# Four key pages regrouped and one modulation product reordered in a decoder step

## What was changed

Blocks 6 to 9 have two pages ahead of them instead of three; blocks 10 to 13 keep three. So 128 pages are left for the attention, and round 31, which had none, has four. The product of the late modulation an0 is made first in SAMPLE, ahead of the score of the new token (`s_new`), rather than after the low-rank products of the samples and the two steps of the maximum. The wait for the bias row stands now between the weight products and the bias products. In the round of PSUM banks an0 comes first.

```diff
-Z_PAGES = [96 + 2 * _m + max(0, _m - 6) for _m in range(MS + 1)]
+Z_PAGES = [96 + 2 * _m + max(0, _m - 10) for _m in range(MS + 1)]
...
-    ring("s_new", "max_t", "max_b", "an0", "an1", *[f"dec{c}" for c in range(NC)], "sum_b", *[f"iclr{c}" for c in range(NC)])
+    ring("an0", "s_new", "max_t", "max_b", "an1", *[f"dec{c}" for c in range(NC)], "sum_b", *[f"iclr{c}" for c in range(NC)])
...
                 if bias is not None:
                     scale = bias // 2 == 2
+                    pe.wait_ge(bmod_in[bias % 2], 16 * (bias // 2 + 1))
                     for m in range(4):
...
             def late_modulations(j):
-                pe.wait_ge(bmod_in[j % 2], 16 * (j // 2 + 1))
                 modulations(f"an{j}", bias=j)
...
+            late_modulations(0)
             pe.wait_ge(softmax_step, NEW_SCORES)
             end(product_of(begin("s_new")[:, 0:64], [(ones[0:8, :], sm(8, 72)[0:8, :])]), "s_new")
...
-            late_modulations(0)
             late_modulations(1)
             lora_products(0)
             pe.wait_ge(softmax_step, PAST_SUMS)
```

## The program it belongs to

```python
m = silu(c) @ w_ada + b_ada            # six modulations: sh1, sc1, g1, sh2, sc2, g2
h = x * (1 + sc1) + sh1
z = h @ w_in
zs_mix = zs + mu_shift * (prev - zs)   # token shift, 1792 columns
...
# prompt: causal attention in blocks of 128 queries, 8 heads
s = q_i . k * scale + F_i - Fk;  p = softmax(s);  out = p @ v
# samples: every query reads its 32 gathered pages and itself
s_past = q . past_k * scale + F_new - F_past
s_new  = q . k * scale
p = softmax(concat(s_past, s_new));  out = p_past @ past_v + p_new @ v
...
y = LN(alpha * x1 + g2 * PEER(x1 * (1 + sc2) + sh2))   # gathered experts
```

## Baseline

| | us |
|---|---|
| median of three runs | 2308.14 |
| the profiled execution's own time | 2307.67 |
| span of the profiled execution | 2306.0 |
| PE busy | 1945.0 (84%) |
| DVE busy | 1593.5 (69%) |
| POOL busy | 1278.4 (55%) |
| ACT busy | 312.4 (14%) |
| blocks z0 to z13 | about 150 to 254 |
| FOX | about 256 to 448.7 |
| SAMPLE | 448.7 to about 479.9 |

### Profiler output for the unedited kernel

One profiled execution on the slowest core, in us unless ns is written; L12 is line 12 of the kernel. 1 busy time (PEld: TensorE's weight loads), 2 busy tenths in 40 slices (PEclk: granted clock), 3 DMA queues, 4 the chain that ended last, 5 costly groups with the idle time before them and its releaser, 6 DMA issues.

```text
span 2306.0 us, 30565 instructions
## 1 busy us (share of the span) xinstructions
PE 1945.0 (84%) x10462; PEld 797.1 (35%) x10462; DVE 1593.5 (69%) x3657; ACT 312.4 (14%) x675; POOL 1278.4 (55%) x1562
## 2 busy tenths in 40 slices
PE   5999999897989888889889689998777777777677
PEld 4444445533445676423333123332111111111111
DVE  2898799765655379567667876666687776767752
ACT  1112333431121112111000101000000000000000
POOL 1343233223544235666667666667677777777774
PEclk7999999888999999999999999999999999999999
DMA  9786777697787649999999999999999999999997
GB/s 319 270 284 214 236 248 266 219 350 251 273 304 245 225 152 378 405 407 406 402 402 404 389 390 405 402 399 401 408 402 408 402 399 409 396 409 397 410 409 293
DMA packets 264737, 794.75 MB, mean 345 GB/s; under 512 B 33344, under 2 KB 64868, under 8 KB 264072
## 3 DMA queue, kind: packets, MB, share of 16 engines
q0 software_dynamic: 191008, 680.63, 77.3%
q1 hardware_dynamic: 73592, 112.32, 14.0%
HBM read 781.66 MB, written 11.17 MB: 344 GB/s over the span
## 4 chain that ended last, share of the span: by engine, by line
PE 34%; DMA 32%; POOL 16%; issue 9%; DVE 7%; ACT 1%; SPq 0%; PEld 0%; POOLq 0%; PEldq 0%; DVEq 0%; ACTq 0%
DMA arena<-in_peer_v,arena 25%; POOL arena L1030 16%; PE banks L1055 12%; PE banks L1730 7%; DMA arena<-in_cache_v 3%; PE banks L1357 3%; PE banks L1233 2%; DMA arena<-in_peer_u,arena 2%; DMA arena<-in_w_ada 2%; PE banks L1240 1%; DVE arena L2243 1%; DVE arena L3021 1%; ACT arena L1800 1%; DVE arena L2248 1%; PE banks L1061 1%
## 5 line engine op out<-in xcount | busy, mean ns | idle before, releaser
L1730 PE MATMUL banks<-arena 128*32 128x512 f32 x2048 | 928.0, 605 | 248.5 <-DMA arena<-in_peer_v,arena 243.1
L3021 DVE CUSTOM_DVE_ANT_0 arena<-arena,banks 128x1024 f32<-128x1024 f32 x496 | 603.8, 1218 | 360.3 <-DMA arena<-in_peer_u,arena 356.8
L1030 POOL DMA_INDIRECT arena<-in_peer_v,arena x520 | 498.4, 958 | 269.3 <-PE banks L1730 141.3
L1030 POOL DMA_INDIRECT arena<-in_peer_u,arena x520 | 495.6, 953 | 200.4 <-issue 151.9
L1730 PEld LDWEIGHTS banks<-arena 128*32 128x32 f32 x2048 | 181.9, 109 | 910.3 <-DMA arena<-in_peer_v,arena 518.0
L1055 PE MATMUL banks<-arena 128*128 128x128 f32 (+6 forms) x1352 | 350.0, 416 | 9.0 <-DMA arena<-in_peer_wq 3.0
L1800 ACT ACTIVATE arena<-banks 128x512 f32<-128x512 f32 (+12 forms) x360 | 153.9, 428 | 1090.6 <-PE banks L1762 344.0
L1006 POOL DMA_DIRECT2D arena<-in_cache_k x256 | 137.4, 537 | 285.9 <-DVE arena L2248 186.7
L1055 PEld LDWEIGHTS banks<-arena 128*128 128x128 f32 (+1 forms) x1352 | 215.9, 194 | 148.2 <-issue 130.8
L1006 POOL DMA_DIRECT2D arena<-in_cache_v x256 | 137.8, 538 | 213.9 <-PE banks L1357 161.3
L2243 DVE TENSOR_TENSOR arena<-arena 128x512 f32<-128x512 f32 x256 | 174.2, 681 | 18.3 <-DMA arena<-scratch_queries 16.5
(11 more groups left out here) (312 smaller groups left out, 1631.5 us busy)
## 6 DMA issues: line engine op xcount, KB each, us to landing
arena<-in_cache_k POOLq DMA_DIRECT2D x256, 256.0 KB, 3.4
arena<-in_cache_v POOLq DMA_DIRECT2D x256, 256.0 KB, 4.4
arena<-in_w_ada SPq DMA_DIRECT2D x12, 2048.0 KB, 14.0
arena<-in_w_in SPq DMA_DIRECT2D x10, 2048.0 KB, 12.1
arena<-in_peer_wq SPq DMA_DIRECT2D x16, 1024.0 KB, 17.3
arena<-in_peer_u,arena POOLq DMA_INDIRECT x520, 10.7
arena<-in_peer_v,arena POOLq DMA_INDIRECT x520, 10.6
scratch_gates<-arena SPq DMA_DIRECT2D x16, 256.0 KB, 3.6
```

The costliest lines, as they stand in the source:

```text
L1030: nc.gpsimd.indirect_dma_start(gathered[:, j, :], None, tables[kind[0]][:, :], OFF(ap=index, axis=0)).then_inc(row_in[j], 16)
L1730: ins = mm(acc[u][32 * j:32 * (j + 1), :], spread[:, n % 2, b, :], gathered_row(("v", t, x))[:, 512 * u:512 * (u + 1)], start=x < 4, stop= ...
L3021: release(nc.vector.tensor_tensor_reduce(out=row, in0=row, in1=h2[:, t, :] if x < WIDE_AT else h2_wide, scale=1.0, scalar=0.0, op0=MUL, op ...
```

## Timing with the edit

Change in run time: +0.65%.

The changed kernel took 2318.64 us (median of five runs, 2316.4 to 2324.34) against 2305.93 us (median of five, 2301.8 to 2309.18). The ratio is 1.0065, with a 95% interval of 1.005 to 1.008: slower, by 12.7 us between the medians and some 15 us by the ratio. The profiled execution has a span of 2318.3 us.

What follows compares the result with a forecast made beforehand. It took the last row to bound the end of FOX and VectorE's softmax chain to bound SAMPLE's sum product. Shift blocks 0, FOX +2.4, score +1.8, PRE -0.7 gave +3.5 us: 2311.6 us, range 2306 to 2316.

Steps and rivals of the forecast that it cites:

- The shift blocks have no use for the pages taken from them: Blocks 6 to 9: VectorE already idles 2.46 us for ScalarE's eviction, so taking pages only lengthens idle time; counted 0.
- FOX, the prompt's attention, ends 2.4 us later: End of FOX: four pages enter a round without any, delaying the last row's reciprocal and scaling; about 2.4 us later.
- The score of the new token comes 1.3 to 2.3 us later: Start of SAMPLE: an0, made first, ends at 452 to 453 and delays the score; 1.8 us taken.
- VectorE's softmax chain sets when the sum product runs: SAMPLE, behind the maximum: the sum product waits on VectorE's chain, so TensorE's saved time is spent waiting; no gain counted.
- The earlier load of an2 gives back 0.7 us in PRE: PRE: an2's load can start some 10 us earlier but was not the last wait; 0.7 us given back.
- The way to a faster kernel named in the prediction: PRE: earlier weight loads empty the queue, value pages land several us sooner; about 2303 us, no separate chance given.

## Afterwards

### Why the prediction was wrong

It forecast 3.5 us more, with a range from about 2 us less to 8 us more; measured were some 15 us by the ratio of 1.0065 (1.005 to 1.008). The direction was right, the size was not: the step that failed took every product of TensorE behind the moved one at the duration it had in the kernel before.

**The main cause: TensorE's clock, which the sum did not have.** Most of the loss arises in SAMPLE, the phase of the samples' softmax, which grew from 31.14 to 43.22 us. In the kernel before, the modulation products an0 and an1 stood back to back there, right ahead of the low-rank products called decay and rate. TensorE came into them at a granted clock of 0.50 (1.2 GHz). The first took 3.64 us and the second 2.07, and from then on the clock was 1.00 (2.4 GHz). The change takes an0 away from there to the head of the phase. In the trace of the changed kernel an1 alone, 3.64 us long, does not bring the clock up, and decay, rate and the next modulation product run at half speed: 7.19 us for the eight matmuls of the rate products instead of 3.70. With an0 left in its old place and only the pages moved, SAMPLE took 31.17 us. With the products of an1 made twice, so that two such runs stand together again, the changed kernel took 1.0021 of the time before instead of 1.0065, and SAMPLE 35.15 us: 8.07 of the 12.08 us went, although TensorE did more work, and what was left is the score of the new token, 4.2 us later than before. The Trainium skill, page "TensorE: Matmul & The Clock Gate", section "Part 1: The HAM clock gate", says that "the default state is throttled, and activity releases the throttle". The traces agree in part: before the change the clock fell at about 449.5 us, when TensorE had stood idle since 448, and it rose in or behind modulation products; but they also show TensorE busy without a break for 16 us at 0.50, and a fall from 1.00 to 0.50 while it was busy. Why one run of modulation products mostly did not raise the clock in time and two did is left open; with the bias row loaded early, one run raised it in its last part.

Point by point:

- *The shift blocks have no use for the pages taken from them.* Right: VectorE's idle time ahead of block 9 grew from 2.46 to 3.66 us, and the last of these blocks came no earlier on it (255.02 against 254.44 us). With the pages moved alone nothing came back; the kernel took 1.0014 (1.0002 to 1.0025).
- *FOX, the prompt's attention, ends 2.4 us later, because the last row's reciprocal and scaling come later.* Near in size, and in part by luck. Counted from the same row maximum (433.68 us before, 434.39 after), the scaling came 1.79 us later and the end of the phase 2.87 us (with the pages moved alone, 2.70). The other 1.08 us lie behind the scaling: TensorE's clock falls there too, and the last turns take 1.97 us instead of 1.09.
- *The score of the new token comes 1.3 to 2.3 us later, as the bias row lands by the time an0's products end.* Mis-sized: 3.87 us. The load of the row, 2 KB, started with the phase, when 2 MB of weights for an1 were still under way (they landed at about 457); TensorE had the row 5.2 us after that start, 1.56 us behind the products. That the weights held it up was not tested. With the row loaded earlier the wait was gone, the score came 2.25 us later than before the change, and SAMPLE fell from 43.22 to 40.81 us.
- *VectorE's softmax chain sets when the sum product runs, so the time that TensorE saves behind the maximum is spent waiting.* This step failed. It held in the kernel before, by little: the sums were ready at 468.65 us and the sum product started at 468.75. It took each product of TensorE at the duration it had there. At half the clock TensorE is the last: the sums were ready at 475.94 us and the sum product started at 478.25. That made 2.05 us from the score to the sum product, and 6.16 us more were lost behind it, on nothing but slower products. The granted clock of 0.53 had been read, and used to price an0 alone; what ended that stretch was not asked.
- *The earlier load of an2 gives back 0.7 us in PRE, the phase behind SAMPLE.* It gave nothing: PRE lasted 67.60 us against 67.30. The load was 8 us earlier in its phase, but the loads behind it hang on products that came later. The way to a faster kernel named in the prediction, value pages landing several us sooner, did not occur: TensorE waited 5.3 us for them in PRE, and 5.0 before.

So against the sum the clock is 8.2 us, the score 2.1, PRE 1.0 and FOX 0.5; with the 3.5 us of the sum that makes 15.3, as the ratio has it.

Two other explanations fall. TensorE's idle time at the end of FOX is not the cause: with the pages alone it is there, and SAMPLE takes 31.17 us. The stops for the bias row and for a bank of PSUM, which the change brings, are a part only: with both away the kernel still took 1.0039 of the time before, with 37.28 us in SAMPLE and a clock of 0.50 from 456 to 480 us.

### What to carry to other kernels

Before a product is moved, look at the granted clock on either side of its old place: where it rises there, the product may also pay for the speed of all that follows, here 8.2 us against the 3.64 us of its own duration. Idle time of TensorE filled early in a phase is no gain in clock when the clock falls again before the long products; here dense products were worth most right ahead of these. A wait for a small transfer has to be priced with what is in flight when it starts, not with its size alone: here 2 KB, issued with 2 MB under way, were there 5.2 us after the start of the phase.

### What the runs showed of the hardware

- With the two stops taken away, TensorE was busy in all of the 16 us from 464 to 480 at a granted clock of 0.50; in that stretch it made the decay, sum and rate products and the first part of a modulation product. A busy TensorE is not a sign of a full clock.
- The clock fell in waits and in work. In the kernel before it fell at about 449.5, when TensorE had been idle since 448. With an0 made twice it fell at about 460.2, and with the two stops taken away at about 453.9, while TensorE was busy without a pause with the samples' low-rank products of 8 columns each.
- In SAMPLE the clock rose in or right behind modulation products in every trace of this case: in an1 behind an0 in the kernel before and with the pages moved alone (at about 463 us), in the second pass where an0 or an1 was made twice, in an1 alone where the bias row came early (at about 467), and otherwise only at the next modulation product, an2, or in the products right behind it (481 to 491 us).
- With the bias row early ten runs of one kernel lie between 2305.56 and 2320.86 us, where 21 runs of the kernel before beside them lie between 2298.39 and 2310.37. The fastest of the ten has the highest mean granted clock (0.978, the lowest is 0.969). That the clock makes this spread was not shown.
- The products of an1 made a second time, 64 matmuls more, made the changed kernel faster by some 10 us (1.0021 against 1.0065).
